# Layer 0 of a two-layer SSD/Conformer/gMLP kernel: its pipeline slots refilled, state updates spread out, start-up and dt tables rearranged

**Profiler page.** The page is one execution under the profiler, slowest core; times in us unless marked ns, Lnnn a source line. Parts: engine busy times, 40 slices in busy tenths (PEclk is TensorE's granted clock), DMA queues, the critical chain, the costliest instruction groups (busy, mean ns, idle before and its releaser), DMA issues.

```text
span 1494.2 us, 18985 instructions; the slowest of 8 cores (1473.8 to 1494.2 us)
## 1 busy us (share of the span) xinstructions
PE 1052.9 (70%) x5820; PEld 515.9 (35%) x5820; DVE 651.0 (44%) x1019; ACT 430.5 (29%) x709; POOL 555.1 (37%) x602
## 2 busy tenths in 40 slices
PE   0088898767518745674567455377788789999996
PEld 0053454445203322332233222133333344444442
DVE  1543333325442334233423346335444465555675
ACT  1131221223615422443244324303322331111122
POOL 3042645624393165316531554323212300000276
PEclk9999999886859866876687665589999999999998
DMA  9968577772511010101010107283220684342043
GB/s 182 284 107 129 105 146 135 149 184 60 129 49 38 8 31 16 37 8 30 16 38 8 44 9 146 49 215 128 84 85 29 132 187 63 43 52 34 23 147 127
DMA packets 103855, 130.19 MB, mean 87 GB/s; under 512 B 43112, under 2 KB 86504, under 8 KB 99664
## 3 DMA queue, kind: packets, MB, share of 16 engines
q0 software_dynamic: 36928, 48.21, 22.0%
q1 hardware_dynamic: 66832, 80.78, 17.3%
HBM read 141.79 MB, written 35.38 MB: 119 GB/s over the span
## 4 chain that ended last, share of the span: by engine, by line
PE 51%; DMA 11%; issue 10%; POOL 9%; DVE 8%; ACT 7%; SPq 2%; DVEq 0%; POOLq 0%; ACTq 0%
PE ps L648 11%; PE ps L595 10%; PE ps L412 6%; PE ps L355 5%; PE ps L615 4%; PE ps L445 3%; DMA arena<-xin 3%; DMA arena<-wbr 2%; POOL arena L1325 2%; DMA arena<-ltD 2%; POOL arena L1343 2%; ACT arena L760 2%; PE ps L426 2%; POOL arena L1247 1%; PE ps L379 1%
## 5 line engine op out<-in xcount | busy, mean ns | idle before, releaser
L595 PE MATMUL ps<-arena 128*128 128x512 bf16 x768 | 174.5, 387 | 18.1 <-DMA arena<-ltD 18.1
L648 PE MATMUL ps<-arena 128*128 128x512 bf16 x768 | 175.2, 381 | 3.5 <-DVE arena L1205 3.5
L1077 DVE SCALAR_TENSOR_TENSOR arena<-arena 128x512 bf16<-128x512 f32 x96 | 78.2, 855 | 157.4 <-ACT arena L760 156.5
L355 PE MATMUL ps<-arena 128*128 128x512 bf16 x576 | 133.9, 390 | 7.5 <-DMA arena<-wbr 7.5
L1414 POOL TENSOR_TENSOR arena<-arena 128x1024 f32<-128x1024 f32 x24 | 56.5, 2356 | 214.7 <-ACT arena L844 214.7
L615 PE MATMUL ps<-arena 128*128 128x512 bf16 x384 | 100.8, 421 | 34.3 <-ACT arena L859 34.2
L456 PE MATMUL ps<-arena 128*128 128x256 bf16 x88 | 25.7, 394 | 129.6 <-DVE arena L1057 90.8
L595 PEld LDWEIGHTS ps<-arena 128*128 128x128 bf16 x768 | 76.1, 99 | 114.7 <-issue 26.4
L412 PE MATMUL ps<-arena 128*128 128x512 bf16 x384 | 102.7, 428 | 3.5 <-ACT arena L712 2.4
L648 PEld LDWEIGHTS ps<-arena 128*128 128x128 bf16 x768 | 72.9, 98 | 84.7 <-issue 5.8
L950 DVE SCALAR_TENSOR_TENSOR arena<-arena,ps 128x256 bf16<-128x256 f32 (+1 forms) x32 | 57.5, 1889 | 99.5 <-ACT arena L688 99.5
(11 more groups left out here) (178 smaller groups left out, 1821.0 us busy)
## 6 DMA issues: line engine op xcount, KB each, us to landing
arena<-ada POOLq DMA_DIRECT2D x12, 1024.0 KB, 11.7
arena<-xin SPq DMA_DIRECT2D x16, 512.0 KB, 35.1
arena<-wout POOLq DMA_DIRECT2D x8, 1024.0 KB, 12.9
arena<-wug POOLq DMA_DIRECT2D x16, 512.0 KB, 5.7
cD<-arena SPq DMA_DIRECT2D x8, 784.0 KB, 5.2
arena<-cD SPq DMA_DIRECT2D x8, 784.0 KB, 5.7
arena<-wbr POOLq DMA_DIRECT2D x8, 768.0 KB, 15.9
arena<-ltD SPq DMA_DIRECT2D x12, 512.0 KB, 4.3
```

The costliest lines, as they stand in the source:

```text
L355: m = e.matmul(b, w[:, k, j * 128:(j + 1) * 128], hT[:, k, tb * 512:(tb + 1) * 512], start=(k == 0), stop=(k == 7))
L595: m = e.matmul(b, V[:, c, kt, :] if L_ else ltt[c % 3][:, kt, :], w[:, k, :], start=(kt == 0), stop=(kt == 15))
L648: m = e.matmul(b, w[:, k, (1 - j) * 128:(2 - j) * 128], hT[:, k, tb * 512:(tb + 1) * 512], start=(k == 0), stop=(k == 7))
L1077: e.scalar_tensor_tensor(MT[d][i % 2], L[di].rearrange("p (r i) -> p r i", r=4), 1.0, CBm[d][:, q * 128:(q + 1) * 128].unsqueeze(1).broadc ...
```

**Timings so far.**

| | before |
|---|---|
| time, median of 3 executions | 1498.46 us (1496.64 to 1565.82) |
| the profiled execution | 1495.91 us |
| its span, slowest core | 1494.2 us |
| spans of the 8 cores | 1473.8 to 1494.2 us |
| PE busy | 1052.9 us (70%) |
| DVE busy | 651.0 us (44%) |
| POOL busy | 555.1 us (37%) |
| ACT busy | 430.5 us (29%) |
| mean DMA throughput | 87 GB/s |

**Task.**

```python
x_s = x_sample + grid_pos_embed(...)              # sin/cos of row and column
h = x * (1 + scale) + shift                       # shift, scale, gate = silu(cond) @ w + b
# mixer A: four groups of four heads, both directions
xbc = silu(depthwise_conv(xbc, a_conv_w, ...))    # 4 taps
dt = softplus(dt_raw + bias); acs = cumsum(dt * a_neg)       # per chunk of 128
y_diag = einsum(C B^T, exp(acs_i - acs_j), x * dt)
chunk_states = einsum(B, exp(acs_end - acs), x * dt)
step: h_in[c] = h;  h = h * chunk_decay[c] + chunk_states[c] # serial over chunks
y_off = einsum(C, exp(acs), h_in)
y = rms_norm((y_diag + y_off + D * x) * silu(z))
# mixer B: u = val * sigmoid(gate); conv of 31 taps; LayerNorm; silu; * silu(gate2)
# layer 0 end: x = layer_norm(ALPHA * x + gate * (concat(yA, yB) @ w_out))
```

**Patch.** Six things are changed. (1) Positions: the row angles of the eight latent tiles are computed in two batches of four tiles (one instruction over 2,048 columns each), and the loads of x are held back behind the first loads of adaLN weights. (2) Transposes and projection are interleaved by token block, with two channel tiles of mixer B for each block; the adaLN products of `ADA` start two channel tiles later. (3) The dt tables are computed between the channel tiles of mixer B; their cumulative sums are three bf16 matmuls of 384 columns for each mask, over a three-way bf16 split of dt*A, where they were 60 matmuls on float32 of 32 columns. (4) The twelve state steps of a group stand one, one and two to a slot in slots 9 to 11, and two to a slot in the first four slots of the group's own scan; the copy into h_in is ScalarE's, the decay VectorE's, the weighting stays GpSimd's. Products of block 0 wait for step 3 alone. (5) A slot's chunk work is split: the decay exponents come ahead of the fill, the carried part (`chunk_carried`) behind it. (6) The fill is dealt anew: raw tiles from slot 11 of the group before on, at most two in a slot; the gate one token block each in slots 8 to 10.

```diff
+        turn_of = lambda ct, tb: tb * 2 + ct if ct < 2 else ct * 3 + tb
+        def states_at(n):
+            a, st = n // 12 + 1, n % 12
+            if a < 4 and 9 <= st:
+                return [(a, k) for k in ((0,), (1,), (2, 3))[st - 9] if a >= 0]
+            if 1 <= a and st < 4 and a <= 4:
+                return [(a - 1, k) for k in (4 + 2 * st, 5 + 2 * st)]
+            return []
...
 # TensorE, start and mixer B
-            transposes(0)
-            transposes(1)
-            transposes(2)
+            for tb in range(3):
+                transposes(tb)
+                for ct in range(2):
+                    branch_tile(ct, tb)
             for ct in range(8 + LAG):
                 for tb in range(3):
-                    if ct < 8:
+                    if 2 <= ct < 8:
                         branch_tile(ct, tb)
                     if ct >= LAG:
                         for pair in ((0,), (1,), (2, 3))[tb]:
                             convolve(ct - LAG, pair)
-                if ct < 8:
-                    ada(*((0, ct + 4) if ct < 2 else (1, ct - 2)))
+                if ct >= 2:
+                    ada(*ADA[ct - 2])
+                if ct == 2:
+                    tables_dt()
+                elif ct == 4:
+                    tables_sums((0, 1))
+                    tables_sums((2, 3, 4))
+                elif ct == 6:
+                    tables_rows()
...
+            def tables_sums(which):
+                e.wait_ge(*of("dtS"))
+                for i in which:
+                    b = ring((0, 1, 2, 3), "etab", i)
+                    for s in range(3):
+                        m = e.matmul(b[:, 0:384], mask16[SUMS[i]], dtS[s], start=(s == 0), stop=(s == 2))
+                    m.then_inc(*up("pe_tables", "etab", i))
...
 # TensorE, the pipeline
+            def chunk_carried(n):
...
-                b = ring((2, 3), "E", g, i)
+                b = ring((0, 1), "E", g, i)
...
-                e.wait_ge(*of("h_in", g, 11))
+                e.wait_ge(*of("h_in", g, 3 if blk == 0 else 11))
...
-            for n in range(-12, 51):
+            for n in range(-13, 51):
                 a, st = n // 12 + 1, n % 12
                 if 0 <= n < 48:
                     chunk_front(n)
-                if a < 4:
+                if 0 <= a < 4:
                     if st == 0:
-                        raw(a, 0, 0)
                         raw(a, 0, 1)
+                        raw(a, 0, 2)
...
                     elif st == 5:
-                        for tb in range(3):
-                            raw(a, 3, tb)
+                        tokens(a, 1)
+                        raw(a, 2, 2)
+                        raw(a, 3, 0)
                     elif st == 6:
+                        raw(a, 3, 1)
+                        raw(a, 3, 2)
+                    elif st == 7:
                         conv4(a, 2)
                         conv4(a, 3)
-                        gate_z(a, 0)
-                    elif st == 7:
-                        tokens(a, 2)
+                if 0 <= n < 48:
+                    chunk_carried(n)
                 if 1 <= n <= 48:
                     chunk_y(n - 1)
                 if n >= 5 and n % 4 == 1:
                     block_squares((n - 5) // 12, (n - 5) % 12 // 4)
-                if a < 4:
-                    if st >= 8:
-                        for k in range(3):
-                            state(a, (st - 8) * 3 + k)
-                    if st == 11:
-                        gate_z(a, 1)
-                        gate_z(a, 2)
+                if 0 <= a < 4 and st == 8:
+                    tokens(a, 2)
+                for g, k in states_at(n):
+                    state(g, k)
+                if 0 <= a < 4 and st in (8, 9, 10):
+                    gate_z(a, (0, 2, 1)[st - 8])
+                if a < 3 and st == 11:
+                    raw(a + 1, 0, 0)
...
 # ScalarE
+            def state(g, k):
...
+                    if not (first and s < 2):
+                        e.wait_ge(*(of("h0", g, d) if first else of("h", g, d, k - 1)))
+                        e.activation(h_in[g % 2][d][:, c, :], hs[d][s], AF.Copy).then_inc(*up("act_scan", "h_in_" + d, g, k))
...
 # VectorE
+                        e.wait_ge(*of("h_in_" + d, g, k))
+                        e.tensor_tensor(v464(hs[d][s]), v464(hs[d][s]), Etab[:, c, 1, hsl].unsqueeze(2).broadcast_to([128, 4, 64]), ALU.mult).then_inc(*up("dve_state", "dec", g, d, k))
...
+            for h in range(2):
+                pr, kr = posR[:, h * 4:h * 4 + 4, :], kinR
+                e.tensor_tensor(pr[:, :, 0:256], freqB.unsqueeze(1).broadcast_to([128, 4, 256]), P("rowv", h * 4, h * 4 + 4).unsqueeze(2).broadcast_to([128, 4, 256]), ALU.mult).then_inc(*up("dve_setup", "arg0", h))
...
 # SyncE
             for t in range(NT):
+                if t == 4:
+                    e.wait_ge(*of("loaded", 2))
+                elif t == 8:
+                    e.wait_ge(*of("x", 5))
                 e.dma_start(out=resid[:, t, :], in_=xin[t * 128:(t + 1) * 128, :]).then_inc(*up("d_x%d" % t, "x", t, by=16))
```

More of the change, by code:

```diff
@@ L280, in build_nc @@
             loads.append((("ada", 0, blk), [(kn(ada_d[0][blk], 8), 0)]))
[L281 to L284, removed]
+        ADA = [(0, 4), (0, 5)] + [(1, blk) for blk in range(6)]
+        for ct in range(10):
+            if ct < 8:
+                loads.append((("branch", ct), [(kn(wbr_d[ct], 8), 0)]))
+            if ct >= 2:
+                L_, blk = ADA[ct - 2]
+                loads.append((("ada", L_, blk), [(kn(ada_d[L_][blk], 8), 0)]))
         for g in range(4):
             loads.append((("S1", g), [(kn(wxbc_d[g], 8), 0)]))
-            loads.append((("S2", g), [(kn(wz_d[g], 8), 0)] + ([(kn(wdt_d, 8), 256)] if g == 0 else [])))
+            loads.append((("S2", g), [(kn(wz_d[g], 8), 0)]))
         for nh, h in ((0, 0), (0, 1), (1, 0)):
@@ L457, in state @@
                 m.then_inc(*up("pe_state", "S", g, k))
[L459 to L482, removed]
             def chunk_front(n):
@@ L660, in scalar @@
             e.activation(freqB, freqB, AF.Exp, scale=-math.log(10000.0) / 256.0).then_inc(*up("act_setup", "freqB"))
[L661 to L665, removed]
-            e.wait_ge(*of("opsc", 0))
+            e.wait_ge(*of("mred", "C"))
+            e.activation(posC, posC, AF.Sin).then_inc(*up("act_setup", "sin", "C"))
@@ L764, in chunk_front @@
                 e.activation(Esb[n % 2], ps[bank_of[("E", g, i)]], AF.Exp).then_inc(*up("act_scan", "read", ("E", g, i)))
+            def state(g, k):
+                if k == 0 and g >= 2:
+                    e.wait_ge(*of("off", g - 2, 11))
+                for i, (d, o) in enumerate((("f", order2), ("b", order1))):
+                    s, c, first, last = o[k]
+                    if not (first and s < 2):
+                        e.wait_ge(*(of("h0", g, d) if first else of("h", g, d, k - 1)))
+                        e.activation(h_in[g % 2][d][:, c, :], hs[d][s], AF.Copy).then_inc(*up("act_scan", "h_in_" + d, g, k))
+                        C.at[("h_in", g, k)] = C.at[("h_in_" + d, g, k)]
             def block_squares(g, blk):
@@ L787, in scalar @@
             e.activation(stat[:, 0, :], stat[:, 0, :], AF.Exp, scale=-0.5).then_inc(*up("act_branch", "brstd"))
-            tables()
-            for n in range(-12, 51):
+            for n in range(-13, 51):
                 a, st = n // 12 + 1, n % 12
@@ L912, in vector, with positions @@
+            def positions(tb):
+                e.wait_ge(*of("sin", tb - 1))
+                for t in range(tb * 4, tb * 4 + 4):
                     e.wait_ge(*of("x", t))
-                    e.tensor_tensor(resid[:, t, 0:512], resid[:, t, 0:512], posR, ALU.add)
+                    e.tensor_tensor(resid[:, t, 0:512], resid[:, t, 0:512], posR[:, t - 4, :], ALU.add)
                     e.tensor_tensor(resid[:, t, 512:1024], resid[:, t, 512:1024], posC, ALU.add).then_inc(*up("dve_setup", "pos", t))
@@ new lines, in split, with tables_dtA @@
+            def split(src, rest, dst, name):
+                for s in range(3):
+                    e.tensor_copy(dst(s), src if s == 0 else rest).then_inc(*up("dve_tables", name, "part", s))
+                    if s < 2:
+                        e.wait_ge(*of(name, "part", s))
+                        e.tensor_tensor(rest, src if s == 0 else rest, dst(s), ALU.subtract).then_inc(*up("dve_tables", name, "rest", s))
+                        e.wait_ge(*of(name, "rest", s))
+            def tables_dtA():
+                e.wait_ge(*of("dtall"))
+                e.wait_ge(*of("aneg"))
+                e.tensor_tensor(dtA, dtall, rowbias[:, 1, :].unsqueeze(1).broadcast_to([128, NT, 32]), ALU.mult).then_inc(*up("dve_tables", "dtA"))
+                e.wait_ge(*of("dtA"))
+                split(dtA.rearrange("p c h -> p (c h)"), dtR, lambda s: dtS[s], "dtS")
+                C.at[("dtS",)] = C.at[("dtS", "part", 2)]
@@ new lines, in vector @@
+            for tb in range(3):
```

(42 more changed lines are left out.)

464 lines of the change are left out of this document (247 added, 217 removed).

**Forecast.** Where the change acts, order and latency were taken to bound the kernel, not TensorE's work. Terms 90 + 30 - 6 + 15 - 5 + 25 = 149 us, plus 10 us for the clock, gave about 1338 us, range 1290 to 1390.

**Outcome.** The edit saved 7.6% of the run time.

The changed kernel took 1383.0 us (median of 4 executions), the kernel before 1497.6 us beside it; the ratio is 0.9245, with a 95% interval of 0.9215 to 0.9274. Ratios are given throughout, because single executions in which one die's cores showed a lower clock are left out of them. The profiled execution of the changed kernel took 1382.7 us, its span is 1380.8 us, 113.4 us less than the 1494.2 us of before.

What follows compares the result with a forecast made beforehand.

Steps and rivals of the forecast that it cites:

- TensorE's order and latency bind mixer A, not its work: Mixer A's slot cycle: 150 us, TensorE busy 91 to 93 us; order and latency bind, not TensorE's work.
- About 30 us a cycle, 90 us over three: Mixer A's slot cycles: fewer waits for state and carried products save about 30 us each, 90 us over three.
- the forecast 22 of its 28 us of waits: State product's waits for VectorE's add and GpSimd's weights in a cycle: some 22 of the 28 us go.
- the forecast 10 of 23 us: Carried product's waits for an exponent in a cycle: fill put ahead of it removes 10 of the 23 us.
- Group 3 gets eight steps into a scan without fill, 6 us back: Last group's scan in mixer A: eight state steps without fill beside them give back 6 us.
- A denser TensorE is granted a higher clock, 10 us: TensorE's clock: denser work should be granted a higher clock, 10 us more saved.
- The first fill loses 30 us, and 15 us for the sums and the softplus chain: First fill: fewer bare state steps and other waits save 30 us; float32 sums and softplus chain leaving the serial stage, 15.
- 5 us come back beside the convolution: Beside the convolution: the sums return there as a few us of matmuls, say 5 us lost.
- 25 us arrive from the start: Start: the first transpose's 32.3 us wait for serial positions goes; full load queues, taps and weights leave 25 us gained.

**Why the prediction was right in its direction, and which of its steps failed.**

**The main cause.** The kernel became 113.4 us shorter (spans of the profiled executions). The scan of the four groups, which runs beside the projection work ("fill") of the next group, gave 54.7 us, the first fill 38.1, and the output projection with layer 1's V 28.5; the stretch beside mixer B's convolution took back 8.5.

In the scan and the first fill two parts act together: the twelve steps of a group's state recurrence stand one or two to a slot over seven slots, where three stood in each of four, and the projection work was dealt so that each of these slots has a piece of it. With the steps lumped again, all else as changed, the middle cycle took 136.6 us for 126.4 and the first fill 128.2 us for 108.9. With the old deal of the fill, all else as changed, the cycle took 136.6 us too, the first fill 120.1 us, and the scan 468.5 us for 441.2. So each of the two is worth 10.2 of the 23.5 us by which the middle cycle fell from 149.9, as long as the other is there.

They are not shown to be the whole cause. The new deal alone, put into the kernel before, left the cycle at 150.2 us, and the changed kernel with the new deal but lumped steps took 136.6: 13.6 us came without any spreading. A change of banks is one part that the waits point to. In the kernel before, three exponent products of a slot shared two PSUM banks (the memory that TensorE writes its results to), and the third waited 23.2 us a cycle for ScalarE to read the first. The changed kernel gives them separate banks, and the wait was 0.2 us a cycle even with the carried part of the slot put back to its old place. What this is worth in a cycle no run measured. An estimate: moving the carried part behind the fill, alone in the kernel before, took the wait from 23.2 to 6.6 us and the cycle from 149.9 to 145.1, so 4.8 us came of 16.6 us of waits, and at that rate the 18.8 to 23.2 us of the banks would be 5 to 7 us of the 13.6. The rest stays open: the split, the engines of a step, GpSimd's order of work and the earlier start of the first block's carried products also lie between those two kernels.

The output stage is a matter of banks as well. The change gives layer 1's V product three banks to take in turn, where it had two, and the output projection three for four. With both put back the stage took 265.9 us, as before the change, in place of 237.2, and V waited 33.8 us in place of 17.0 for its banks to be read.

**"TensorE's order and latency bind mixer A, not its work."** Right. TensorE issues the same products a cycle, 507 and 510, in 127 us in place of 150.

**"About 30 us a cycle, 90 us over three."** The term was mis-sized: the three cycles gave 60.7 us. The sum counted three cycles of 150 us, but the first took 136.9 us and gave only 12.2; the two others gave 23.5 and 25.0. Three things stand behind the size.

- The state side lost less than the forecast 22 of its 28 us of waits: 28.4 us a cycle became 22.0. Where two steps stand in one slot, the second still waits, 3.8 us in slot 11 of that cycle.
- The carried side lost far more than the forecast 10 of 23 us: 23.2 us became 2.3. The prediction took this for a wait for an exponent with no other work behind it, to be covered by moving the fill. It was a wait for a shared bank.
- The parts that were to help cost time instead. With the carried part put back ahead of the fill the cycle took 120.7 us and the span was 11.5 us shorter than the changed kernel's. With copy and decay back on GpSimd the cycle took 123.0 us, with both back 119.5. In the changed kernel the token transposes wait 14.4 us a cycle for VectorE, which has the decay and the later carried product in its queue; before it was 2.7 us.

**"Group 3 gets eight steps into a scan without fill, 6 us back."** Right: its scan took 65.3 us for 59.2.

**"A denser TensorE is granted a higher clock, 10 us."** The clock did rise, from 0.74 to 0.84. Its size is not cleanly apart from the rest: TensorE's busy time of a cycle fell by 6.0 us, and that is part of the 23.5 us already counted.

**"The first fill loses 30 us, and 15 us for the sums and the softplus chain."** Near: 38.1 us for 45. Undoing the spread gives 19.3 us of it back, undoing the deal 11.2, each give or take 5 us; the sums and the softplus chain were not put back by themselves. The waits of the state products went almost wholly, from 41.4 to 1.8 us, but one of 28.1 us that the prediction did not see came up behind them: ScalarE waits for mixer B's first normalised tile, and the silu of the 4-tap convolution stands behind that in its queue.

**"5 us come back beside the convolution."** Nearly: that stretch is 8.5 us longer. New on it are 2.5 us of sums and two adaLN products of 1.9 us each that stood in the start before; the dt products, some 2.5 us, stood at its end before and stand in its middle now. The rest was not traced further.

**"25 us arrive from the start."** This step failed: the first convolution product starts at 139.8 us, for 139.3. The wait for the serial positions did go from 32.3 to 13.4 us and the first projection did start at 57.2 us in place of 90.4, but the order that was to use this lost it again. Transposes and position additions of the second token block stand behind the second channel tile, whose weights take 36.6 us to land. With the transposes put ahead of the projection again, the first convolution product started at 111.0 us and the kernel took 0.9054 of the time before. The gain of batched positions and reordered loads is thus 28 us, as sized, and the interleaving by token block cost all of it.

**What the forecast left out, and luck.** Layer 1's V has three banks in place of two and the output projection three in place of four; this was in the diff and not in the sum. The 28.5 us it brought make up for most of what the cycles fell short, and that is luck: with those banks put back the kernel took 1408.5 us, outside the forecast's range of 1290 to 1390. The terms of the sum make 159 us, which gives 1339.5 us where the text has "about 1338". Of these 159 us 113.4 came in the span. The shortfall of 45.6 is 39.3 in the scan (with the 10 for the clock), 6.9 in the fill, 3.5 beside the convolution and 25.5 at the start, less 29.6 that came in the output stage and behind it.

**What to carry to other kernels.**

A recurrence whose steps pass through several engines costs its round trip only where nothing stands behind it in TensorE's queue: put one step and one block of independent work by turns. Make both moves, since undoing either one here cost 10 us of a cycle of 126. Where an edit moves many things at once, look for the small ones: a wait of 23.2 us a cycle was for a shared bank and went with two lines on banks, not with the reordering that was meant for it. Before interleaving two stages, look when the data of each arrives: work that waits for a load holds back everything behind it in the same queue, and what is ready should stand ahead of it. Count the readers of an accumulation bank: where two engines read each tile, three banks in place of two, taken from a stage that then waited 0.9 us, brought 28.5 us.

**What the runs showed of the hardware that was not expected.**

- With the DMA queues full (busy share 0.93 over the first 70 us), the 768 KB of weights of the second channel tile took 36.6 us from issue to landing; the median of all eight such loads is 14.5 us. The kernel before paid the same elsewhere: 18.8 us to store the first convolution tile and 12.1 us to read it back, where the medians after are 5.4 and 3.8.
- A decay of 128x256 float32 with a broadcast factor took a median of 806 ns on VectorE (408 to 2,989) and 612 ns on GpSimd (602 to 617), so moving it to VectorE made the step longer, not shorter. The long ones ran beside GpSimd: 411 to 429 ns where GpSimd ran nothing, a median of 1,239 ns where it was busy over 90% of the time. An add of the same shape with one operand in a PSUM bank took 407 to 423 ns either way. The other seven cores show the same, with medians of 889 to 1,240 ns beside a busy GpSimd.
- The same busy share of TensorE came with different clocks: from 500 to 620 us the kernel with the old deal of the fill was busy 79.2 us at 0.74, the changed one 78.1 us at 0.82 with 42 products more. Busy time at a low clock is in part the low clock itself.
